# A decoder step on one core: preparation of sparse attention in another order, with stores and copies that only the program's end waits for

**Profiler page.** How to read it: one execution, slowest core, us unless ns; L and a number is a source line. 1 busy time by engine, 2 the same in 40 slices (tenths; PEclk the granted TensorE clock), 3 DMA queues, 4 the chain that set the end, 5 groups by cost and what they waited for, 6 DMA issues and landing times. The chain is left out here.

```text
span 3428.9 us, 56469 instructions
## 1 busy us (share of the span) xinstructions
PE 3172.1 (93%) x23855; PEld 2974.9 (87%) x23855; DVE 1614.0 (47%) x1684; ACT 1275.6 (37%) x1311; POOL 194.1 (6%) x133
## 2 busy tenths in 40 slices
PE   7899999875679999999999999967899999999999
PEld 6798999844349999999999999945399999999999
DVE  5543444346754544334443353755545443344433
ACT  5422345324663433233332332334134433234332
POOL 0000000002430000000000000024100000000000
PEclk9999999969889999999999999977799999999999
DMA  6456454333764455545554445312744554555453
GB/s 220 157 160 204 141 156 137 118 105 125 232 198 162 141 167 163 168 162 170 160 170 162 162 156 164 123 33 92 266 149 146 163 168 161 171 161 169 162 168 130
DMA packets 317565, 541.97 MB, mean 158 GB/s; under 512 B 18277, under 2 KB 115551, under 8 KB 316136
## 3 DMA queue, kind: packets, MB, share of 16 engines
q1 hardware_dynamic: 316728, 534.45, 47.7%
q10 hardware_dynamic: 624, 4.46, 0.3%
HBM read 519.59 MB, written 27.55 MB: 160 GB/s over the span
## 5 line engine op out<-in xcount | busy, mean ns | idle before, releaser
L551 DVE TENSOR_TENSOR project_weights_low<-ring_x,project_weights_high 128x2048 fp32r<-128x2048 f32 x344 | 788.6, 2292 | 1182.7 <-ACT project_weights_high L454 1182.5
L454 ACT ACTIVATE project_weights_high<-ring_x 128x2048 fp32r<-128x2048 f32 x344 | 658.8, 1915 | 1252.3 <-PE project_banks L382 1252.3
L380 PE MATMUL project_banks<-high,project_weights_high 128*128 128x288 f32 x2560 | 761.8, 298 | 27.6 <-DVE project_weights_low L541 23.8
L381 PE MATMUL project_banks<-low,project_weights_high 128*128 128x288 f32 x2560 | 760.3, 297 | 0.0
L382 PE MATMUL project_banks<-high,project_weights_low 128*128 128x288 f32 x2560 | 760.1, 297 | 0.0
L380 PE MATMUL project_banks<-up_high,project_weights_high 128*128 128x288 f32 x2048 | 605.4, 296 | 0.0
L381 PE MATMUL project_banks<-up_low,project_weights_high 128*128 128x288 f32 x2048 | 605.2, 296 | 0.0
L382 PE MATMUL project_banks<-up_high,project_weights_low 128*128 128x288 f32 x2048 | 605.1, 295 | 0.0
L380 PEld LDWEIGHTS project_banks<-high,project_weights_high 128*128 128x128 f32 x2560 | 487.0, 190 | 29.3 <-DVE project_weights_low L541 24.5
L381 PEld LDWEIGHTS project_banks<-low,project_weights_high 128*128 128x128 f32 x2560 | 486.6, 190 | 0.0
L382 PEld LDWEIGHTS project_banks<-high,project_weights_low 128*128 128x128 f32 x2560 | 485.4, 190 | 0.0
(11 more groups left out here) (516 smaller groups left out, 3019.6 us busy)
## 6 DMA issues: line engine op xcount, KB each, us to landing
ring_x<-in_w_up_dram SPq DMA_DIRECT2D x128, 1024.0 KB, 5.5
ring_x<-in_w_down_dram SPq DMA_DIRECT2D x128, 1024.0 KB, 5.0
ring_x<-in_gla_w_in_dram SPq DMA_DIRECT2D x40, 1024.0 KB, 5.0
h<-in_cache_nsa_kv_dram SPq DMA_DIRECT2D x256, 128.0 KB, 2.3
ring_x<-in_w_out_dram SPq DMA_DIRECT2D x32, 1024.0 KB, 5.0
ring_x<-in_nsa_w_in_dram SPq DMA_DIRECT2D x28, 1024.0 KB, 5.1
ring_x<-in_w_mem_kv_dram SPq DMA_DIRECT2D x16, 1024.0 KB, 5.4
sp_keys_values<-in_cache_nsa_kv_dram SPq DMA_DIRECT2D x64, 256.0 KB, 3.9
```

Of the source, the lines that this page charges most:

```text
L380: nc.tensor.matmul(bank, w_high, moving_high[:, kt], start=(kt == 0), stop=False)
L381: nc.tensor.matmul(bank, w_high, moving_low[:, kt], start=False, stop=False)
L454: nc.scalar.activation(weights_high[:, c % 2], g.ring[:, c % RING], ACT.Copy).then_inc(rounded, 1)
L551: nc.vector.tensor_tensor(weights_low[:, c % 2], g.ring[:, c % RING], weights_high[:, c % 2].bitcast(F32), ALU.subtract).then_inc(split, 1)
```

**Timings so far.**

| | us |
|---|---|
| median of 3 runs (lowest, highest) | 3429.28 (3426.02, 3430.26) |
| profiled execution, its own time | 3430.75 |
| its span | 3428.9 |
| TensorE busy (matmul) | 3172.1 (93%) |
| VectorE busy | 1614.0 (47%) |
| ScalarE busy | 1275.6 (37%) |
| GpSimd busy | 194.1 (6%) |

**Task.**

```python
# per layer: memory keys and values of the prompt, an output of the step
mkv_p = (rms_norm(mem_prompt, g_mem[i]) @ w_mem_kv[i]).reshape(bp, MEM_LEN, 2, MEM_HEADS, HEAD_DIM)
...
# sparse layer: 12 query heads, 2 key/value heads, head width 128
q, rows, win, gates, qm_p = nsa_split(hp @ nsa_w_in[j], nsa_gate_b[j])
mix_p = nsa_attention(rms_norm(q, nsa_g_q[j]), pos_p, rows, wk, wv, wpos, gates, rel_bias, *nsa_w)
...
ks = rms_norm(rows[:, :, 2], g_k[1])          # keys of the selected branch
kw = rms_norm(win_k, g_k[2])                  # keys of the window
s = einsum(q, k) * HEAD_DIM ** -0.5 + bias(distance)
...
wcat = jnp.concatenate([state_nsa_win[j], win_new], axis=1)
nsa_win_s.append(wcat[:, -min(WINDOW, wb + ls):])   # 508 old rows of each of 8 batches, and 4 new ones
```

**Change tried.** In `start`, the second layer's memory keys are stored between two weight loads, once they are there, and the store of its memory values counts a semaphore that only the program's last block waits for. So do the window's DRAM to DRAM copies in `prepare_sparse`. In that block the loads are reordered, the prompt queries are transposed in between the rows, ScalarE squares them from PSUM, and VectorE sums the squares along the free axis in place of 24 one-column matmuls. Key squares come first. The sampled queries are placed first, their squares are summed there by four one-column matmuls, and only their gain is applied; their scale goes to `q_scale_sampled`, and `attend_sampled` multiplies by it as it takes scores out of PSUM. The bias flips come last and alternate between two PSUM tensors.

```diff
@@ start, sync
-            load_first_chunks(sp, g, next_chunks, TOTAL)
-            sp.wait_ge(copied, 3 * QT)
-            for t in range(QT):
-                sp.dma_start(out(1, 0, t), keys[:, t]).then_inc(stored, 16)
+            def store_keys(b):
+                if b == 2:
+                    sp.wait_ge(copied, 3 * QT)
+                    for t in range(QT):
+                        sp.dma_start(out(1, 0, t), keys[:, t]).then_inc(stored, 16)
+
+            load_first_chunks(sp, g, next_chunks, TOTAL, store_keys)
             sp.wait_ge(copied, 4 * QT)
             for t in range(QT):
-                sp.dma_start(out(1, 1, t), g.mem_v[1][:, t]).then_inc(stored, 16)
+                sp.dma_start(out(1, 1, t), g.mem_v[1][:, t]).then_inc(g.mem_v_stored, 16)
...
-            sp.wait_ge(stored, 16 * 3 * QT)
+            sp.wait_ge(stored, 16 * 2 * QT)
@@ store_tokens, sync
             sp.wait_ge(stored, 16 * (QT + 1))
+            sp.wait_ge(g.mem_v_stored, 16 * QT)
+            sp.wait_ge(g.window_copied, 16 * BATCH)
@@ prepare_sparse
+        TURNS = [("rows", n) for n in range(4)] + [("queries", n) for n in range(3)] + [
+            ("rows", 4), ("queries", 3), ("rows", 5), ("queries", 4), ("rows", 6), ("queries", 5), ("rows", 7), ("rows", 8)]
...
-            sp.dma_start(g.near[:], bass.AP(u, 0, [[1, P], [DISTS, HEADS], [1, T_COLS]])).then_inc(loaded, 16)
+            sp.dma_start(gate_rows[:], a.gate_rows).then_inc(loaded, 16)
+            sp.dma_start(g.sparse_masks[:], a.sparse_masks).then_inc(loaded, 16)
             sp.dma_start(bias[:], g.bias_dram).then_inc(loaded, 16)
-            sp.dma_start(g.sparse_masks[:], a.sparse_masks).then_inc(loaded, 16)
-            sp.dma_start(gate_rows[:], a.gate_rows).then_inc(loaded, 16)
+            sp.dma_start(g.near[:], bass.AP(u, 0, [[1, P], [DISTS, HEADS], [1, T_COLS]])).then_inc(near_loaded, 16)
...
                 sp.dma_start(a.nsa_win_sample[0, b, 0:WINDOW - STEP], a.state_nsa_win[0, b, STEP:WINDOW]
-                             ).then_inc(stored, 16)
+                             ).then_inc(g.window_copied, 16)
@@ prepare_sparse, tensor
+            for at, (what, n) in enumerate(TURNS):
+                if at == 3:
+                    pe.wait_ge(k_squared, 1)
+                    for o in range(KEYS):
+                        mm = nc.tensor.matmul(sums_ps[32 * o:32 * o + 32, 3, 0:TOKENS], g.ones[:, 0:32], squares[:, o],
+                                              start=True, stop=True, skip_group_check=True)
+                    mm.then_inc(k_summed, 1)
+                rows(n) if what == "rows" else queries(n)
+            pe.wait_ge(own_squared, 1)
+            for t in range(PAIRS):
+                mm = nc.tensor.matmul(sums_ps[:, 3, OWN_AT + t:OWN_AT + t + 1], own_squares[:, t], g.ones[:, 0:1],
+                                      start=True, stop=True, skip_group_check=True)
...
-            for k in range(HEADS):
-                for i in range(QT):
-                    nc.tensor.matmul(rows_ps[:, 2, k * QT + i:k * QT + i + 1], q_squares[:, k, i * P:(i + 1) * P],
-                                     g.ones[:, 0:1], start=True, stop=True, skip_group_check=True)
-            nc.tensor.matmul(rows_ps[:, 3, 0:OWN_Q], g.ones[:], q_squares[:, :, SEQ:TOKENS], start=True, stop=True
-                             ).then_inc(q_summed, 1)
...
+            pe.wait_ge(k_inverse, 1)
+            pe.wait_ge(q_squared, Q_SETS)
+            pe.wait_ge(q_mean, 1)
+            pe.wait_ge(blank, 1)
+            for o in range(KEYS):
+                mm = nc.tensor.matmul(sums_ps[:, o, 0:TOKENS], spread[:, o], inverse_rms[:], start=True, stop=True)
+            mm.then_inc(spread_done, 1)
+            pe.wait_ge(near_loaded, 16)
             flat = g.near[:].rearrange("p h c -> p (h c)")
             for n in range(FLIPS):
-                wait(pe, flip_copied, n)
+                if n == 0:
+                    pe.wait_ge(gates_read, 1)
+                elif n == 1:
+                    pe.wait_ge(scaled, 1)
+                else:
+                    pe.wait_ge(flip_copied, n - 1)
...
-                    mm = nc.tensor.matmul(sums_ps[:, o], g.sparse_masks[:, SP_FLIP:SP_FLIP + P], flat[:, at:at + 512],
+                    mm = nc.tensor.matmul(flip_ps[n][:, o], g.sparse_masks[:, SP_FLIP:SP_FLIP + P], flat[:, at:at + 512],
                                           start=True, stop=True)
@@ prepare_sparse, scalar
-            nc.scalar.activation(q_squares, g.p[:, 0:HEADS], ACT.Square).then_inc(q_squared, 1)
+            def queries(n):
+                act.wait_ge(q_turned, n + 1)
+                nc.scalar.activation(q_squares[:, n], sums_ps[:, n % 3], ACT.Square).then_inc(q_squared, 1)
@@ prepare_sparse, vector
+            for n in range(Q_SETS // 2):
+                dve.wait_ge(q_squared, 2 * n + 2)
+                linked(nc.vector.tensor_reduce(q_rms[:, 8 * n:8 * n + 8], q_squares[:, 2 * n:2 * n + 2].rearrange(
+                    "p s (u d) -> p (s u) d", d=HD), AX_X, ALU.add))
...
+            nc.vector.tensor_scalar(g.q_scale_sampled[:], q_rms[:, UNITS:], SCALE, None, ALU.mult)
@@ attend_sampled, vector
-                linked(nc.vector.tensor_tensor(s_cmp[:], s_ps[:, 0].rearrange("p (t n) -> p t n", t=PAIRS),
-                                               cmp_bias[:].unsqueeze(1).to_broadcast([P, PAIRS, P]), ALU.add))
+                for t in range(PAIRS):
+                    last = nc.vector.scalar_tensor_tensor(s_cmp[:, t], s_ps[:, 0, t * P:(t + 1) * P], q_scale(t),
+                                                          cmp_bias[:], ALU.mult, ALU.add)
+                linked(last)
...
-                    last = nc.vector.tensor_tensor(
+                    last = nc.vector.scalar_tensor_tensor(
                         to[:, first:first + wide * SEL_LEN].rearrange("p (n k) -> p n k", k=SEL_LEN),
-                        bank[:, 0:wide * SEL_LEN].rearrange("p (n k) -> p n k", k=SEL_LEN),
-                        sel_bias[:, t, c * 8:c * 8 + wide].unsqueeze(2).to_broadcast([P, wide, SEL_LEN]), ALU.add)
+                        bank[:, 0:wide * SEL_LEN].rearrange("p (n k) -> p n k", k=SEL_LEN), q_scale(t),
+                        sel_bias[:, t, c * 8:c * 8 + wide].unsqueeze(2).to_broadcast([P, wide, SEL_LEN]), ALU.mult, ALU.add)
```

More of the change, by code:

```diff
@@ L1368, in prepare_sparse @@
         normed = [(t, gk + 1) for t in (SEL_K, SEL_K + 1)] + [(t, gk + 2) for t in (WIN_K, WIN_K + 1)]
[L1369 to L1377, removed]
+        KEYS = len(normed)
+        UNITS = HEADS * QT
+        Q_SETS = UNITS // 4
+        squares = sb("squares", [P, KEYS, TOKENS])
+        inverse_rms = sb("inverse_rms", [P, TOKENS])
+        spread = sb("spread", [P, KEYS, P])
         key_gain = sb("key_gain", [P, BRANCHES])
+        own_squares = sb("own_squares", [P, PAIRS, P])
+        q_rms = sb("q_rms", [P, UNITS + PAIRS])
         neg_bias = sb("neg_bias", [BRANCHES * HEADS, 1])
@@ L1382, in prepare_sparse @@
         bias = sb("bias", [HEADS, DISTS])
+        q_squares = g.ring[:].rearrange("p b k n -> p (b k n)")[:, 0:Q_SETS * 512].rearrange("p (s n) -> p s n", n=512)
         rows_ps = ctx.enter_context(nc.psum_tensor("prep_rows_ps", [P, 4, 512], F32))
[L1384 to L1390, removed]
+        sums_ps = ctx.enter_context(nc.psum_tensor("prep_sums_ps", [P, 4, 512], F32))
+        OWN_AT = TOKENS
+        own_sums = sums_ps[:, 3, OWN_AT:OWN_AT + PAIRS]
+        rows_turned, rows_copied, q_turned, q_squared, k_squared, k_summed, k_mean, k_root, k_inverse, spread_done, \
+            scaled, own_copied, own_squared, own_gained, own_summed, q_mean, q_root, link, neg_done, gate_exp, \
+            gates_done, gates_turned, gates_read, biased, bias_read, flipped, flip_copied, loaded, near_loaded, stored, \
+            blank, own_blank = map(sem, (
+                "rows_turned", "rows_copied", "q_turned", "q_squared", "k_squared", "k_summed", "k_mean", "k_root",
+                "k_inverse", "spread_done", "scaled", "own_copied", "own_squared", "own_gained", "own_summed", "q_mean",
+                "q_root", "link", "neg_done", "gate_exp", "gates_done", "gates_turned", "gates_read", "biased",
+                "bias_read", "flipped", "flip_copied", "loaded", "near_loaded", "stored", "blank", "own_blank"))
         FLIP_BANKS = 3
         FLIPS = HEADS * T_COLS // (512 * FLIP_BANKS)
+        flip_ps = [(rows_ps, sums_ps)[n % 2][:, 0:FLIP_BANKS] for n in range(FLIPS)]
         block = ctx.enter_context(nc.Block())
@@ L1425, in _ @@
                 sp.dma_start(a.nsa_win_sample[0, b, 0:WINDOW - STEP], a.state_nsa_win[0, b, STEP:WINDOW]
-                             ).then_inc(stored, 16)
-            sp.wait_ge(stored, 16 * (QT * 2 + 1 + 2 * BATCH + 4))
-            sp.wait_ge(loaded, 16 * 4)
+                             ).then_inc(g.window_copied, 16)
+            sp.wait_ge(stored, 16 * (QT * 2 + 1 + BATCH + 4))
+            sp.wait_ge(loaded, 16 * 3)
```

(173 more changed lines are left out.)

3 lines of the change are left out of this document (removed).

**Outcome.**

| | before | after |
|---|---|---|
| median, first runs (4 each) | 3429.14 us (3426.02 to 3430.26) | 3394.65 us (3392.88 to 3394.94) |
| median, later group of runs (7 and 4) | 3431.55 us (3425.55 to 3435.65) | 3395.26 us (3393.54 to 3398.28) |
| profiled execution, its own time | 3430.75 us | 3394.94 us |
| its span | 3428.9 us | 3393.1 us |

The work has hardly changed, as the first part of the page of after says (engine, busy us, share of the span, instructions): TensorE is busy 16 us less, VectorE 3 us more.

The account below looks back on a forecast made before the run. The prediction took chains of short, dependent work between two stages as the bound, with no engine at its peak. Sum: 3429.3 - 5.5 (opening block) - 22.5 (preparation) + 1 (sampled attention) = 3402 us; range 3395 to 3411.

Parts of the forecast that it names:

- The copies' wait alone is worth nothing: End of the sparse attention preparation: the 8 MB window copies land 14.4 us before the block ends; dropping only their wait gives nothing.
- The block becomes 22.5 us shorter: Preparation of sparse attention: with sums of squares beside the row transposes, it ends near 706 us, about 22.5 us off.
- Row and query transposes with ScalarE's copies: Preparation's first step: ScalarE, with 15 copies and squares of 0.6 us and a table load, ends near 687 us.
- gates and bias: Preparation, after ScalarE ends near 687 us: gates and bias products add 4 us.
- spreading: Preparation, after gates and bias products: spreading adds 2 to 4 us.
- The three flips of the bias table: Preparation's end: three flips in two buffers, 2.8 to 5.4 us each at the two clocks, then a last copy of 1.45.
- The opening block gives 5.5 us: Opening block's end: without the 5.8 us wait for the memory values' store, the next stage moves up about 5.5 us.
- The sampled attention gives 1 us back: Sampled attention: scaling scores as they are taken out costs 0.74 us against 0.68, some 1 to 2 us in all.
- The way to the other side that was feared: Sampled attention: unawaited copies delay page loads and more vector operations stretch every batch, about 3437 us; chance of slower 0.02.
- The sum has no term for what follows the block: Prompt's attention after the preparation: the copies run into it, it has no transfers of its own; no time change was counted.

**Why the prediction was right in its mechanism and too small in its sum.**

The main cause of the measured outcome is the shorter chain inside the preparation of sparse attention, together with the copies that no longer hold the block's end. With that part alone, and the opening block as before, the kernel took 3404.05 us beside 3431.55, 27.5 of the 34.5 to 36.3 us that the whole change gives. Neither half of it does this by itself: moving only the copies' wait left the kernel at 3429.83 us (ratio 0.9999), and putting that wait back into the changed kernel cost 16 us (3411.24). In the traces the block took 54.4 us in the old order, 44.0 in the new order with the copies awaited, and 30.3 with both.

Point by point:

- *The copies' wait alone is worth nothing, because they land 14.4 us before the block ends.* Right, and measured. The prediction let the copies run on into the prompt's attention and went by the compute chain alone. That held: with the copies awaited the changed block ends with them, at 711.5 us and not at 698.
- *The block becomes 22.5 us shorter.* Right in kind and 1.6 us too small: it became 24.1 us shorter, 54.0 to 54.9 us in the traces of the old order (mean 54.4), 30.3 to 30.4 in three of the new one. The steps were the forecast ones. Row and query transposes with ScalarE's copies took 13.2 us (12.7 forecast), gates and bias 3.6 (4), spreading 3.7 (2 to 4). The three flips of the bias table ran at full clock, 2.74 to 2.81 us each, where the forecast had allowed for 2.8 to 5.4; that allowance is where it was too long.
- *The opening block gives 5.5 us.* Too small by 1.5: it gave about 7.0 in the traces, where the next stage starts at a mean of 127.9 us in place of 135.0. The wait was 5.8 us, but the keys' store, issued in 0.98 us just ahead of the values', left that place too, and the values' issue fell from 1.41 to 0.83 us; against that, the queue now waits 0.9 us for the values to be ready. The medians are too noisy to say: 3.9 us with this part alone (0.3 to 7.5), 8.8 on top of the preparation's part.
- *The sampled attention gives 1 us back.* That fits, but is within the scatter: 178.2 us became 179.2, in means of four traces each that scatter by 2 to 3 us, and the new form takes 738 ns for 678. The way to the other side that was feared, page loads held up by the copies, did not come: in the kernel after no transfer ran from 709 to 712 us, and the first page load was issued at 785.
- *The sum has no term for what follows the block.* This is the step that failed: the prompt's attention was put at nothing, without a reason, though TensorE now comes to it from other work. It became 1.9 us shorter, from a mean of 89.2 us (88.7 to 89.8 in three traces) to 87.3 (86.7 to 88.5 in three), with its code unchanged. Its opening, 48 products of eight columns, took 10.38 us at half the clock in the kernel before and 7.15 us in the kernel after. Four added dense products in the old kernel, with nothing else changed, brought it to 7.27 us. In the one trace of the changed kernel where these products ran at half the clock again, 10.15 us, the attention took the 88.5.

The sum should have read 7.0 + 24.1 + 1.9 - 1.0 = 32.0 us, or about 3397; three terms were too small or missing, by 1.6, 1.5 and 1.9 us, all on one side. What is left to the 34.5 us measured, 2.5 us, is not settled. The rest of the program behind the sampled attention took 2429.5 to 2433.0 us in four traces of the old order and 2426.8 to 2432.7 in four of the new one. That scatter of 6 us, part of it TensorE's clock in code that nobody touched, covers the difference. It also makes it luck on which side of the range's end the time fell: the two medians of the kernel after are 3394.65 and 3395.26 us.

How the 24.1 us divide inside the block is read from the two traces; its parts were not run one by one. Before, from one TensorE step to the next: 11.1 us to the gates (4.4 of them a wait for their load, issued behind the large one), 3.4 gates and bias, 15.7 flips, 9.0 sums of squares, 7.1 roots and reciprocals, 8.5 spreading to the end. After: 13.2, 3.6, then 3.7 spreading and 9.8 flips to the end. Sums and roots, 16.1 us, now run beside the transposes.

**What to carry to other kernels.**

A wait at the end of a block is worth only what it ends behind the next-latest one. Before dropping it, read which engine ends last; before speeding that engine up, read what will then end last, and move both together. When a block is shortened, look also at the clock at which TensorE enters the next one, and put dense products last if the order is free: here that shortened the next opening by 3 us in three of four traces, too little for the medians to show alone. A store whose data stays in place can be left to the program's end: here that gave, by the traces, about its 5.8 us wait and the issue time around it.

**What the runs showed of the hardware that had not been expected.**

TensorE's granted clock at the attention's opening depended on what came before. In four traces where it came from more than 4 us without a product, all 48 products ran at half speed, 1.2 GHz (0.50 in the windows). In four where dense 512-column products came just before, three had a mean of 0.74 to 0.76 over the 48 products (in the kernel after 1.00 and then 0.52), and one was at 0.51 throughout. The Trainium skill, page "TensorE: Matmul & The Clock Gate", section "What's actually happening", says that the clock follows how busy the array has been and stands at 1.2 GHz after idling. The four entries from idling agree, at 0.50; in one of them, the kernel before, the clock still stood at 1.00 from 724.9 to 728.0 us, with no product running, and had fallen when the products began. The fall inside the products is more than that sentence explains: TensorE's row is busy without a gap there, and so it is in the kernel before from 708.5 to 712 us, where one-column products ran at 0.50 after the first of them, from 704.5 to 706.5 us, had run at 1.00.

The eight DRAM to DRAM copies of 1016 KB each were acknowledged 27.2 us after the first was issued (issue 5.05 us, wait 22.1), with TensorE idle for 15.5 us of it when they were awaited.
